# Causal mask of a forgetting attention: a VectorE minimum on the stored exponentials, and P times V one group later

### Which function is being tuned?

```python
logits = einsum('bqhd,bkhd->bhqk', q[:, s0:e], k[:, :e]) * scale
logits = logits + c_bh[:, :, s0:e, None] - c_bh[:, :, None, :e]
mask = qpos[:, None] >= arange(e)[None, :]
logits = where(mask[None, None], logits, -inf)
p = softmax(logits, axis=-1)
outs.append(einsum('bhqk,bkhd->bqhd', p.astype(v.dtype), v[:, :e]))
```

### Which lines change?

The pass that added the negative tile is gone. After E, a VectorE minimum, in place on each 128x128 diagonal block of `PT`, takes the block against a constant that is 3e38 where a key may be seen and 0 elsewhere. In program order PV of group k-1 stands where PV of group k stood; E and S keep their places, and there are still three `PT` buffers.

```diff
@@ emit_S
-                   QpT[kb][0:KROWS, I * 512 + q0:(I + 1) * 512], True, not dg,
+                   QpT[kb][0:KROWS, I * 512 + q0:(I + 1) * 512], True, True,
                    [B(n_ + "%d" % kb) for n_ in ("Kd", "Ka", "Ki", "Qd", "Qa", "Qi")], [PB[pb]])
-                if dg:
-                    mm(pss[:, pb * 512 + co:pb * 512 + co + 128], identb[:], trimaskb[:], False, True,
-                       [B("identb"), B("trimaskb")], [PB[pb]])
@@ emit_E
             act(PT[k % 3][:, 0:512 * nb], ps(sb, nb), AF.Exp, [PB[sb + i] for i in range(nb)], [B("PT%d" % (k % 3))], scale=0.125)
+            dgs = [bi * 512 + co for j, q0, bi, co, dg in g if dg]
+            for o in dgs:
+                v = PT[k % 3][:, o:o + 128]
+                tt("dve", v, v, trimaskb[:], ALU.min, [B("PT%d" % (k % 3)), B("trimaskb")], [B("PT%d" % (k % 3))])
@@ the loop over groups
-            emit_PV(k)
+            if k >= 1:
+                emit_PV(k - 1)
@@ behind the loop
+        emit_PV(G - 1)
         while fill:
             pop_fill()
@@ _consts
-    trimask = np.where(np.arange(128)[:, None] <= np.arange(128)[None, :], 0.0, NEG).astype(np.float32)
+    trimask = np.where(np.arange(128)[:, None] <= np.arange(128)[None, :], 3.0e38, 0.0).astype(np.float32)
```

### What did one profiled run look like?

How to read it: one execution, slowest core, us unless ns; L and a number is a source line. 1 busy time by engine, 2 the same in 40 slices (tenths; PEclk the granted TensorE clock), 3 DMA queues, 4 the chain that set the end, 5 groups by cost and what they waited for, 6 DMA issues and landing times.

```text
span 1202.4 us, 22286 instructions; the slowest of 8 cores (1194.2 to 1202.4 us)
## 1 busy us (share of the span) xinstructions
PE 1135.3 (94%) x7624; PEld 562.6 (47%) x7624; DVE 501.6 (42%) x878; ACT 503.6 (42%) x692; POOL 242.0 (20%) x268
## 2 busy tenths in 40 slices
PE   3898989999999998998999999999999999999994
PEld 1345555565555554443444444444444444444441
DVE  2545543523221111676222276443334433344456
ACT  3233657878888886334222343111111111111343
POOL 3000000000001000446222103233333223332220
PEclk8889999999999999998999999999999999999998
DMA  7943551211244421201511553030303032130025
GB/s 191 230 122 104 130 134 52 61 47 44 69 90 74 98 45 25 39 2 43 115 27 27 102 187 71 1 71 1 70 1 71 14 57 38 34 71 1 1 88 193
DMA packets 33678, 85.42 MB, mean 71 GB/s; under 512 B 5392, under 2 KB 13680, under 8 KB 30032
## 3 DMA queue, kind: packets, MB, share of 16 engines
q0 software_dynamic: 9776, 45.86, 19.1%
q1 hardware_dynamic: 23504, 38.10, 11.1%
q10 hardware_dynamic: 288, 0.03, 0.0%
HBM read 99.88 MB, written 13.17 MB: 94 GB/s over the span
## 4 chain that ended last, share of the span: by engine, by line
PE 86%; DMA 4%; DVE 4%; ACT 3%; issue 2%; DVEq 0%; SPq 0%; ACTq 0%; POOLq 0%
PE pss L359 86%; ACT PT L363 2%; DMA xres<-xown 1%; DVE hprev L377 1%; DMA xbuf<-xown 1%; DMA QpT<-QT 1%; DMA WV<-wproj 1%; DVE x1T L371 1%; ACT sq L363 0%; DMA out<-ostg 0%; DVE ostg L377 0%; DVE hown L377 0%; DVE yst L371 0%; DVE QT L381 0%; DVE sig L371 0%
## 5 line engine op out<-in xcount | busy, mean ns | idle before, releaser
L363 ACT ACTIVATE PT<-pss 128x1024 bf16<-128x1024 f32 (+1 forms) x288 | 269.7, 974 | 90.0 <-PE pss L359 89.4
L371 DVE TENSOR_TENSOR x1T<-pss,x1T 128x512 f32<-128x512 f32 x256 | 176.3, 691 | 247.6 <-PE pss L359 219.9
L359 PE MATMUL pss<-aT,fdn 128*128 128x512 bf16 x1024 | 226.7, 379 | 0.6 <-DVE x1T L371 0.6
L359 PE MATMUL pss<-h2T,fup 128*128 128x512 bf16 x1024 | 226.2, 379 | 0.0
L363 ACT ACTIVATE rl<-pss 128x512 f32<-128x512 f32 x128 | 76.3, 597 | 333.3 <-PE pss L359 327.6
L371 POOL TENSOR_TENSOR aT<-rl 128x512 bf16<-128x512 f32 x128 | 133.7, 1045 | 265.4 <-ACT rl L363 252.1
L359 PE MATMUL pss<-QpT,KpT 86*128 86x512 bf16 (+3 forms) x640 | 167.7, 348 | 11.8 <-ACT PT L363 8.1
L359 PEld LDWEIGHTS pss<-aT,fdn 128*128 128x128 bf16 x1024 | 100.2, 98 | 121.6 <-issue 1.4
L359 PEld LDWEIGHTS pss<-h2T,fup 128*128 128x128 bf16 x1024 | 100.1, 98 | 120.9
L359 PEld LDWEIGHTS pss<-VP,PT 128*128 128x128 bf16 x2176 | 100.0, 97 | 58.4 <-issue 11.2
L359 PE MATMUL pss<-VP,PT 128*128 128x65 bf16 x2176 | 113.3, 193 | 5.9 <-DVE yst L371 5.5
(11 more groups left out here) (124 smaller groups left out, 1007.9 us busy)
## 6 DMA issues: line engine op xcount, KB each, us to landing
xbuf<-xprev POOLq DMA_DIRECT2D x16, 512.0 KB, 9.2
xres<-xown SPq DMA_DIRECT2D x32, 256.0 KB, 3.8
fup<-w_up POOLq DMA_DIRECT2D x8, 1024.0 KB, 10.5
fdn<-w_down POOLq DMA_DIRECT2D x8, 1024.0 KB, 10.3
out<-ostg SPq DMA_DIRECT2D x32, 256.0 KB, 2.1
xbuf<-xown POOLq DMA_DIRECT2D x12, 512.0 KB, 8.3
scrt<-kst SPq DMA_DIRECT2D x32, 128.0 KB, 2.6
KpT<-scrt SPq DMA_DIRECT2D x8, 512.0 KB, 5.5
```

The lines of the kernel that those rows point to most:

```text
L359: S.op("pe", lambda e, a=(out, lhsT, rhs, start, stop): e.matmul(a[0], a[1], a[2], start=a[3], stop=a[4]), r, w)
L363: S.op("act", lambda e, a=(out, in_, func, scale): e.activation(out=a[0], in_=a[1], func=a[2], scale=a[3]), r, w)
L371: S.op(eng, lambda e, a=(out, in0, in1, op): e.tensor_tensor(a[0], a[1], a[2], a[3]), r, w)
```

### How fast was the old version?

| what | value |
|---|---|
| time, median of 3 | 1213.16 us |
| profiled execution | 1203.93 us, span 1202.4 us (core 7) |
| PE, DVE, ACT, POOL busy | 94%, 42%, 42%, 20% |
| chain that ended last | PE 86%, DMA 4%, DVE 4%, ACT 3% |
| 300 to 360 us, of 60 us | PE 58.67, ACT 50.40, DVE 13.58 us, granted clock 1.00 |
| 360 to 420 us, of 60 us | PE 57.85, ACT 51.01, DVE 10.82 us, granted clock 1.00 |
| mask passes (identity times tile) | 128, median 220 ns from start to end, first at 76.3, last at 471.5 us |
| VectorE cast 128x256, f32 to bf16 | 425 ns |

### What did the forecast say?

The prediction took TensorE, over 95% busy in about 400 us of attention, as the bound, with ScalarE's exponentials close behind. About 6 us less and 8 of 11 us more made 2 us slower, 1215.2 us, range 1205 to 1226.

### Did it help?

Slower: a run takes 0.94% more time than it did.

The kernel takes 1223.0 us, the median of 4 runs (1221.25 to 1224.26), beside 1213.04 us of the kernel before, measured beside it: 10 us slower, a quotient of 1.0082. The ratio on record, 1.0094 with a 95% interval of 1.0073 to 1.0114, is taken over the runs in the fast state alone. The profiled execution took 1221.25 us; that of the kernel before took 1203.93 us, 9 us less than its median here, so the two profiles are compared in the attention, not over their whole spans.

What follows compares the result with a forecast made beforehand.

Steps and rivals of the forecast that it cites:

- The wait and its length: Attention: an exponential, started 0.15 us after its scores' end before, waits for eight more PV passes and starts about 0.25 us later.
- What the wait costs: Attention: later exponentials delay TensorE by 3.5 us plus 7.5 us, 11 us on paper, of which 8 were counted.
- some 70 cycles of two groups and one lump of projection passes: Attention, two groups and one lump of fill: no slack left, 0.05 us lost in each cycle, 3.5 us.
- 30 places where groups follow without such passes: Attention, three groups without fill: TensorE already waits for ScalarE, 8.1 us in all; each place 0.25 us longer, 7.5 us.
- some delays fall where TensorE has slack: Attention: the reason given for counting only 8 of the 11 us of added delay.
- just in time: Two-group cycles with fill: the second exponential ends at 307.07 us, the scores needing its banks start at 307.08: no slack.
- ScalarE's 90 us of idle time: Before the exponentials: may absorb later starts almost everywhere, leaving 7.7 us less 1 or 2, 1207 us; chance of faster 0.36.
- What the removed passes bring: Attention, TensorE: 128 mask passes gone at 0.06 us each, at most 7.7 us, about 6 counted.
- The minimum hidden by the later passes: Attention: the minimums go to VectorE, idle half the time there, and PV one group later hides them.

### Why was the prediction right in direction and too small?

The forecast was 1215.2 us, 2 us slower, in a range of 1205 to 1226 us that allowed for both signs, with a chance of 0.40 for slower and 0.36 for faster. The kernel took 1223.0 us, 10 us more than before. Below, "attention" is the time from the start of the first exponential to that of the last, on a core whose clock fell there no more than on the others compared.

**The main cause.** The attention keeps its exponentials in three buffers in turn. An exponential may start when its scores are done and when the P-times-V passes of three groups earlier have read its buffer. Queued one group later, these passes stand right behind the scores that the exponential takes, so an exponential that was ready to start with its scores waits for up to eight more passes. The count of exponentials that wait on this buffer's other instructions rose from 11 to 158 of 288; the later passes alone, with the masks left on TensorE, lengthened the attention from 393.6 to 405.5 us and the kernel by 0.95%; a fourth buffer brought that to 394.3 us, and brought the kernel before, where the passes stand well ahead, nothing (393.5).

**The wait and its length: right.** The forecast was that an exponential starts about 0.25 us later. The typical distance from the end of the scores to the exponential's start (the last two of the four windows of queries, groups off the diagonal, after an idle ScalarE) was 0.15 us before, 0.40 after, and 0.15 with the change and a fourth buffer.

**What the wait costs: the step that failed.** On paper the prediction had 11 us: 3.5 for some 70 cycles of two groups and one lump of projection passes, 0.05 us each, and 7.5 for 30 places where groups follow without such passes, 0.25 us each. It then counted 8, "since some delays fall where TensorE has slack". Three buffers in place of four cost 11.2 us with masks on TensorE and 12.2 with the minimum, so the deduction was wrong, and that 11 came so near was luck: both of its terms are off and the errors cancel. This is seen when TensorE's passes are matched one by one between three and four buffers, later passes in both, and the distance from each start to the next is compared. With masks on TensorE 11.0 us are found in scores that directly follow P-times-V passes (123 places), with the minimum 11.8:

| scores that directly follow P times V | on paper | masks on TensorE | minimum |
|---|---|---|---|
| other passes stood ahead of the group before | 70 places, 3.5 us | 96 places, 6.6 us | 96 places, 7.3 us |
| none there either | 30 places, 7.5 us | 27 places, 4.3 us | 27 places, 4.5 us |

In the first row 35 of the 96 places lost over 0.1 us, mostly 0.17 to 0.25, and most of the others nothing. The prediction had these cycles just in time: the exponential that empties the banks would end at 307.07 us, and the scores that need them started at 307.08. But in these traces no scores start less than 0.14 us after that exponential's end (36 sets of scores start within 0.16 us of it before, 95 after), so such a cycle is late by 0.13 us and not early by 0.01. In such places ScalarE's 90 us of idle time, which the prediction named as the strongest way to a gain, absorbed nothing. Why the other cycles had slack was not traced.

**What the removed passes bring: too large.** The prediction counted 6 of the at most 7.7 us that 128 passes at 0.06 us can give. Measured, the swap of passes for minimums brought 3.7 us of attention with four buffers and 2.7 with three. At four buffers part of it went into waits: those of TensorE that the profile records from 70 to 490 us grew from 21.8 to 24.8 us, 1.2 of them for the minimums.

With both terms as measured the sum is 11.9 less 2.7, 9.2 us in the attention, where the prediction had 8 less 6, 2 us. The rest, 0.8 us by the medians and 2 by the ratio of 1.0094, was not placed; the interval is 2.5 us to either side.

**The minimum hidden by the later passes: right, and it mattered more than I thought.** With the later passes TensorE waited for minimums 3 times, 1.3 us. With the passes in their old place it waited 15 times, 7.4 us, and the kernel was 0.55% slower than before, although I had expected that order to be free of the loss. A minimum takes a median of 225 ns. The Trainium skill, "VectorE: DVE Perf Modes", has a table (section on the TRN2 errata) with a fixed term of 58 cycles for such an operation, and says under it, from a longer copy, that the measured fixed term is nearer 150; with 64 cycles for 128 bf16 elements at two per cycle and 0.96 GHz these give estimates of 127 and 223 ns, and this trace bears out the second. The queue ahead of it can make it late: the longest such wait lasted 1.2 us, and VectorE was at other operations for 2.0 us just before.

**Not foreseen.** With four buffers and the masks kept, the later passes took the second of the four windows from 88.1 to 84.6 us and added 2.6 us to the third and 1.8 to the fourth. Beside the kernel before, TensorE's wait in the second window for the normalized output of a finished head (VectorE) fell from 4.5 to 1.8 us, with 2.4 us the longest wait before; in the third it rose from 1.1 to 2.7. The order moved these waits, and the sum nearly cancelled; why each moved as it did was not tested.

### What carries over to other kernels?

When work is queued later, list the buffers that it reads and ask who writes them next: a ring that was deep enough for the old order may be one short for the new, and the wait appears on the producer, not on the work that was moved. Look in the trace for the time from an input's end to its consumer's start: if it grows by just the length of what was moved (here from 0.15 to 0.40 us, eight passes of 30 ns), suspect the buffer, and one more buffer is the test, tried on the old order too. When a start is set against a deadline, take the handover from one engine to the other from the trace (here 0.14 us from an exponential's end to the scores that use its banks). The Trainium skill, "Perfetto Trace Analysis", section "Identifying Performance Opportunities", says that the same gap repeating on the engine that should be saturated can mean too few buffers. The trace agrees: TensorE's scores start late in 52 places by over 0.1 us, mostly 0.17 to 0.25; with a fourth buffer that gap is gone, and the exponentials wait 17 times in place of 158.

### What did the runs show of the hardware?

Scores never started less than 0.14 us after the end of the exponential that empties their banks, and an exponential that had waited for P-times-V passes started 0.15 us after them. Eight of these passes, each with its own weight load, took 0.24 us of TensorE from start to the next start (306.84 to 307.08 us in the kernel before, core 7), 30 ns each, although each load is recorded with some 97 ns.

The granted clock of TensorE differed from core to core, and much of the difference between their spans goes with it. In the windows view from 485 to 600 us (behind the attention), cores 0 and 4 of the kernel after read (us, busy time of each engine, then PEclk, DMA share, GB/s):

```profile
485.00:600.00 115.00, 110.39 (x564) 48.33 (x573) 67.85 (x128) 39.74 (x66) 49.75 (x49) 0.92 0.27 51
...
485.00:600.00 115.00, 111.37 (x602) 49.76 (x601) 69.36 (x129) 39.73 (x67) 52.76 (x52) 0.98 0.25 52
```

TensorE was 96 to 97% busy on both, and its mean clock was 0.92 of 2.4 GHz on the one and 0.98 on the other. On core 0 it fell to 0.81 twice, for 15.2 us from 493.9 and from 572.4 us, and to 0.50, which is 1.2 GHz, for 6.8 us; on core 4 to 0.81 for 4.7 us and to 0.50 for 3.4. In the stretches at 0.81 TensorE had been busy, and stayed so (14.8 of 15 us), when the clock rose again. The spans were 1219.7 and 1204.8 us, the mean clock over the span 0.971 and 0.984, which is some 35 and 19 us lost. In the kernel before, the clock from 485 to 600 us stood at 0.97 on three cores, whose spans were 1200.9 to 1202.4 us, and at 1.00 on the others. With four buffers and the later passes every core read 0.99 or 1.00 from 475 to 600 us, and that kernel was 0.24% faster than before though its attention was no shorter. Whether the order of the attention brings these falls of the clock or they fall by chance was not tested, and what they add to the 10 us beside the 9.2 us of the attention stays open.
